# Order of two groups of transfers at the start of the even projection

**Profile.** One profiled execution on the slowest core, in us unless ns is written; L12 is line 12 of the kernel. 1 busy time (PEld: TensorE's weight loads), 2 busy tenths in 40 slices (PEclk: granted clock), 3 DMA queues, 4 the chain that ended last, 5 costly groups with the idle time before them and its releaser, 6 DMA issues. The chain is left out here.

```text
span 4921.9 us, 47118 instructions
## 1 busy us (share of the span) xinstructions
PE 3652.9 (74%) x15047; PEld 2147.6 (44%) x15048; DVE 1789.0 (36%) x3970; ACT 885.8 (18%) x1625; POOL 593.3 (12%) x813
## 2 busy tenths in 40 slices
PE   5997566754577999499969999154788657499995
PEld 2343333442233444244448887143566423244442
DVE  2000688854332111320046664424554321411113
ACT  1000322221010000110023332013444310100001
POOL 0000422232000000100021111022211110000001
PEclk8999555666788999799979988575788868799997
DMA  6662210002117964312120000141000031476463
GB/s 232 235 206 95 69 42 21 16 29 79 41 49 291 323 235 145 109 66 80 52 76 16 31 31 1 42 108 31 18 15 5 36 108 41 163 278 217 169 217 139
DMA packets 219220, 511.53 MB, mean 104 GB/s; under 512 B 30545, under 2 KB 87722, under 8 KB 212109
## 3 DMA queue, kind: packets, MB, share of 16 engines
q1 hardware_dynamic: 194752, 431.15, 25.5%
q0 software_dynamic: 16768, 52.57, 3.2%
q10 hardware_dynamic: 7504, 25.35, 1.3%
HBM read 440.26 MB, written 80.87 MB: 106 GB/s over the span
## 5 line engine op out<-in xcount | busy, mean ns | idle before, releaser
L785 PE MATMUL z_ps<-w_cols,featT 128*128 128x438 f32 (+1 forms) x1664 | 635.8, 539 | 3.6 <-PEq L114 3.6
L785 PEld LDWEIGHTS z_ps<-w_cols,featT 128*128 128x128 f32 x1664 | 313.3, 191 | 330.3 <-issue 330.3
L2356 PE MATMUL g_ps<-wg,xT 128*128 x736 | 327.5, 598 | 1.7 <-ACT xT L2385 0.8
L2373 PE MATMUL y_ps<-wd,hT 128*128 x736 | 326.8, 597 | 1.3
L2356 PE MATMUL u_ps<-wu,xT 128*128 x736 | 323.4, 592 | 0.0
L812 DVE COPY z_cols<-z_ps 128x438 f32<-128x438 f32 (+1 forms) x52 | 32.1, 617 | 658.0 <-PE z_ps L785 546.8
L2413 DVE TENSOR_TENSOR hid<-sg,u_ps 128x512 f32<-128x512 f32 x46 | 31.6, 686 | 608.1 <-PE u_ps L2356 608.1
L1025 ACT ACTIVATE lg<-lg,nmax 128x128 f32<-128x128 f32 (+7 forms) x192 | 143.7, 748 | 521.0 <-DVE nmax L1010 520.7
L993 PE MATMUL t_ps<-ident,lg 128*128 128x128 f32 x816 | 154.9, 324 | 106.8 <-ACT probT L1032 66.7
L877 PE MATMUL mix_ps<-w_out_cols,featT 128*128 128x512 f32 x512 | 222.6, 595 | 0.0
L2356 PEld LDWEIGHTS g_ps<-wg,xT 128*128 128x128 f32 x736 | 141.2, 192 | 180.0 <-issue 180.0
(11 more groups left out here) (737 smaller groups left out, 5640.9 us busy)
## 6 DMA issues: line engine op xcount, KB each, us to landing
wg<-in_w_expert_gate SPq DMA_DIRECT2D x32, 2048.0 KB, 8.3
wu<-in_w_expert_up SPq DMA_DIRECT2D x32, 2048.0 KB
wd<-in_w_expert_down SPq DMA_DIRECT2D x32, 2048.0 KB
w_ada_later<-in_w_ada SPq DMA_DIRECT2D x40, 1024.0 KB, 5.4
y_slots<-y_rows ACTq DMA_DIRECT2D x46, 512.0 KB, 8.0
cx<-z_even SPq DMA_DIRECT2D x24, 512.0 KB, 4.7
w_cols<-in_o_w_in SPq DMA_DIRECT2D x12, 886.0 KB, 7.0
z_odd<-z_cols SPq DMA_DIRECT2D x48, 221.5 KB
```

What stands on the lines that cost most here:

```text
L785: last = pe.matmul(acc[q % 4][:, 0:n], featT[:, k, m * P:(m + 1) * P], w[i % 2][:, k, 0:n], start=(k == 0), stop=(k == KC - 1))
L2356: last = pe.matmul(ps[:, :], xT[:, j, :], wt[:, ring, j, :].rearrange("p one f -> p (one f)"), start=(j == 0), stop=(j == KC - 1))
L2373: last = pe.matmul(y_ps[:, cols], hT[:, f, :], X.down[:, ring, f, cols] .rearrange("p one f -> p (one f)"), start=(f == 0), stop=(f == FC ...
```

**Old kernel.**

| what | value |
|---|---|
| median of 3 runs | 4928.44 us |
| the profiled execution's own time | 4923.68 us |
| its span | 4921.9 us |
| mean granted TensorE clock | 0.819 |
| TensorE (PE) busy | 3652.9 us, 74% |
| the projection's main matmuls (L785, both layers) | 1664, 635.8 us busy |
| modulation matmuls (L453) | 320, from 132.8 to 427.6 us |

**Task.**

```python
def ada_mod(c, w, b):
    m = jax.nn.silu(c) @ w + b
    return [u[:, None, :] for u in jnp.split(m, 6, axis=-1)]

def even_project(h, w_in, q_norm, k_norm):
    b, t, _ = h.shape
    q, kv, qi, ki, wi, bg, cg, xin = split_cols(h @ w_in, EVEN_SPLITS)
    ...
```

**Patch.** SyncE issues the biases and the first four units of modulation weights first, and the two fill transfers after them. What is waited for at the end of the stage stays the same.

```diff
             @block.sync
             def _(sp):
-                filling = finite_slots(sp, G, slots_filled) if fill else 0
                 if later:
                     for u in range(ADA_RING):
                         A.load(sp, G, u)
+                filling = finite_slots(sp, G, slots_filled) if fill else 0
                 for i, (c0, n) in enumerate(chunks):
```

**Estimate beforehand.** It took TensorE as the bound where the change acts. The 9.49 us wait plus 0.86 and 0.57 us of slow matmuls made 10.9 us off 4928.44 us: 4917.5 us, range 4908 to 4927 us.

**After the run.** New time over old: 0.9972, so close to no change.

The changed kernel took 4912.46 us, median of 9 runs (4903.13 to 4918.95), against 4926.24 us for the kernel before, median of 9 (4923.86 to 4934.82). The ratio is 0.9972 with a 95% interval of 0.9962 to 0.9981: 9 to 19 us less, 13.8 us by the medians.

What follows compares the result with a forecast made beforehand.

Steps and rivals of the forecast that it cites:

- The 9.49 us wait goes, all of it: Before the first modulation product: unit 0 lands near 112 to 120 us, wanted at 123.3 us, so 9.49 us go.
- TensorE's slow stretch after the wait goes too, 0.86 + 0.57 us: Just after the wait: first product 1.93 us against 1.07 later, next 16 matmuls 6.72 against 6.15; both excesses go.
- The sum, 10.9 us to 4917.5 us: Whole kernel: the wait and both slow pieces save 10.9 us, 0.22% of 4928.44 us, and the gain reaches the end.
- The copy ends some 10 us later, near 141 us, and unit 4 has 6 us of slack: Fill ends near 141 us; unit 4, issued behind it near 125 us, is wanted about 151.8 us, some 6 us slack.
- The way to be slower that was named: Mixed transfers run slower, unit 4 lands near 170 us, an 18 us wait there, about 4936 us; slower given 0.05.
- The unit was late because it stood behind the copy in one queue: At the first product: unit 0 is issued behind both fill transfers on one queue; swapping the order leaves nothing large ahead.

**Why the prediction was right, and where a step of it was off.**

The main cause of the measured outcome: before, TensorE stood still for 9.49 us at its first modulation product because the first of the 1 MB weight units, issued at 106.61 us behind a 7.5 MB copy (the fill), landed only at 132.7 us. With the first four units issued ahead of the copy, unit 0 landed 6.1 us after its issue at 105.04 us, and the product ran at 123.06 us without a wait. From the end of the 48 projection matmuls ahead of this product to the next stage it took 347.98 us before and 336.98 us after, 11.0 us less. With the copy put off to the last sixth of the stage it took 336.98 us too, so the copy's place ahead of the units was the whole loss.

- **The 9.49 us wait goes, all of it.** Right: no product waits for weights any more. Unit 0 landed at 111.1 us and the fourth unit at about 119 us, as forecast (near 112 and 120). Putting only unit 0 ahead of the copy moved the wait to unit 1, at 6.89 us, and gained 2.2 us of the 11.0, so one unit ahead is not enough; two or three were not tried.
- **TensorE's slow stretch after the wait goes too, 0.86 + 0.57 us.** Right: the first product took 1.06 us instead of 1.93, the 16 matmuls behind it 6.15 instead of 6.72. The granted clock, 0.78 and 0.71 of 2.4 GHz on the mean in the two stretches of 10 us around the wait, stayed at 1.00 after. With one unit ahead, the wait of 6.89 us was likewise followed by a product of 1.93 us. The Trainium skill's page "TensorE: Matmul & The Clock Gate", section "What's actually happening", has the two levels, 1.2 and 2.4 GHz, and the fall after idleness; the trace agrees.
- **The sum, 10.9 us to 4917.5 us.** The stage became 12.0 us shorter: 9.49, 0.87 and 0.57 as forecast, and 1.00 us that was not: the first 48 matmuls took 19.97 us instead of 20.97. TensorE's weight loads there took 0.34 us each at first and 0.19 us from 108.77 us on before, from 107.52 us on after; that is 6.5 and 4.4 us after the first matmul, so TensorE stayed about 2 us longer at the lower clock before. The runs do not tie this to the order of the transfers: the same 48 matmuls took 19.59 to 20.97 us in the four kernels with the copy issued first, and 19.97 to 20.64 us in the three with all four units first. So the change is worth 11.0 us of the stage. The median of the whole moved by 13.8 us, to 4912.46 us, 5.0 us below the forecast. Of these, 2.2 us are the starting point (4928.44 us was the median of three runs, that of nine is 4926.24 us), and 2.9 us are the difference of 13.8 and 10.9. The 95% interval of 9 to 19 us holds both, so it is not settled whether these 2.9 us are real. From the next stage's start to the end, which the change does not touch, single profiled executions took 4450.6 us before and 4457.0 us after, which is why the two spans differ by 4.8 us only.
- **The copy ends some 10 us later, near 141 us, and unit 4 has 6 us of slack.** Unit 4 is the fifth, loaded once unit 0 has been used, and so behind the copy. The direction was right, the sizes somewhat off. The copy is two transfers, 4 MB and then 3.5 MB; the 26.5 us that the prediction gives to the larger belong to the second and smaller, and the first took 16.5 us. The second landed at 103.0 + 26.5 = 129.5 us before and at 108.8 + 33.8 = 142.6 us after, 13 us later. Unit 4, issued at 124.19 us, took 23.4 us, so it landed at 147.6 us against a product at 151.38 us: 3.8 us of slack. (The forecast for this product, four steps of 7.1 us from 123.3 us, gives 151.7 and not 151.8 us.) With the copy doubled the fifth product waited 18.51 us, and the kernel was slower than before, 4932.97 us with a ratio of 1.0016 (1.0003 to 1.0028). The way to be slower that was named exists, but needs another 7.5 MB.
- **The unit was late because it stood behind the copy in one queue.** As a reason this was incomplete. With the copy issued just as early from ScalarE's queue the wait was still 9.70 us. In 10 us the copy's queue moved 71 packets with 3.42 MB, the other queue 69 packets with 0.09 MB: the engines took packets nearly in turn, and the copy's were some 48 KB long. By their bytes and landing times those 69 packets were not weights but four small bias transfers, which the prediction leaves out: they stand ahead of unit 0 in SyncE's queue, this queue moved only their 0.26 MB up to 128 us, and the last of them took 25.5 us to land. With the copy in ScalarE's queue and cut into rows of 2 KB the wait was gone, at 4912.02 us and a ratio of 0.9963 (0.9949 to 0.9977), and unit 0 landed ahead of two pieces of the copy that had been issued before it. With the same cut in SyncE's own queue the wait was 14.69 us, because the short rows held SyncE's issues until unit 0 could go at 121.73 us, and because the unit then took 14.3 us to land. So here small transfers were held up in one queue by what was issued before them, and beside another queue by the length of that queue's packets. For the units that are issued first, the changed order avoids both.

**What to carry to other kernels.**

Where a large transfer that nobody waits for until the end of a stage is issued ahead of loads that an engine needs soon, issue the loads first, as many of them as the engine takes while the large transfer runs (four were enough here, one was not), and compute when the next load behind it is wanted: here 3.8 us were left. Moving the large transfer to another queue was no cure by itself (a wait of 9.70 us for 9.49): count packets and bytes of both queues in the stretch, and if one queue gets turns without bytes, cut the other's rows short. Read such a small gain from the length of the stage: the nine runs of the kernel before alone ranged over 11 us (4923.86 to 4934.82 us), as much as the gain.

**What the runs showed of the hardware.**

- The 16 DMA engines took packets of two queues nearly one for one, whether these were 48 and 1.3 KB long on the mean (71 and 69 packets in 10 us) or 2.0 and 6.8 KB (535 and 457). The bytes of each queue went by the length of its packets: with the copy in long packets the other queue moved 0.09 MB in these 10 us, with the copy in rows of 2 KB it moved 3.09 MB.
- Two queues of two issuing engines could change the order of landing: with the copy in rows of 2 KB on ScalarE's queue, a 1 MB load issued on SyncE at 106.32 us landed at 115.5 us, ahead of two 2 MB pieces of the copy, issued at 103.04 and 103.76 us. The Trainium skill's page "DMA: Bandwidth & Descriptors", section "Issuing engines are not separate DMA queues", says that transfers issued by several engines interleave on the same 16 DMA engines, and that issuing from several saves only the time of issuing. The trace agrees with the interleaving; the load gained more than the time of issuing, since it passed transfers that had been issued before it.
- Issuing can itself block. One unit's issue on SyncE took 16.87 us while the doubled copy was in flight, against 0.3 to 0.5 us for most others, and four issues of the copy in rows of 2 KB took 13.60 us on SyncE and 21.88 us on ScalarE, against 1.3 us for the two of the uncut copy. ScalarE's first copy of sums came at 124.96 us there, against 117.28 us in the changed kernel; TensorE did not wait for it.
